# K and V projected directly behind GR, gates and RO behind the scores, bias loaded from ScalarE's queue, first loads in larger pieces

### What does this kernel compute?

```python
z = h @ w_in                                  # qa ka va | qr kr vr gr | ga gb
s = where(valid, q @ k.T * dh**-0.5 + bias, -inf); A = softmax(s) @ v
R = intra + cross                             # retention, per-head decay, rotary q and k
rn = head_group_norm(R) * silu(gr)
m = sigmoid(ga) * (A @ w_attn_out) + sigmoid(gb) * (rn @ w_ret_out)
x = x + rms_norm(m @ w_o)
x = x + rms_norm(square(relu(rms_norm(x) @ w_ff_up)) @ w_ff_down)
```

### What does the change do?

The stream and TensorE's order become KR, QQ, VR, GR, K, V, GB, RO, GA, AO. On the cores with many key rows the retention sums come between the halves of K; scores stand right behind V, and GB, RO and GA behind the scores. The bias is loaded by ScalarE's queue behind the retention sums, no longer by the weight queue. The first key rows come in one piece of 512 KB (two of 256 KB before), the first weight unit in two pieces of 512 KB (four of 256 KB before), and for 512 key rows the rest of the keys in pieces of 512 KB and 1 MB (three of 512 KB before). One more warm-up matmul is issued. PSUM banks are dealt anew. The memory of V is given to the stream only after AO.

```diff
-ORDER = ["KR", "QQ", "VR", "GR", "GB", "K", "RO", "GA", "V", "AO", "WO", "U0"] + ...
+ORDER = ["KR", "QQ", "VR", "GR", "K", "V", "GB", "RO", "GA", "AO", "WO", "U0"] + ...
...
+        if self.NK == SEQ:
+            self.pieces = [(0, 2, 0), (2, 4, 1), (4, 8, 2)]
...
                          (AT["V", 1] + 1, [("w_used", AT["V", 1] + 1)], hi + places)]
                 if TN == 4:
                     spare += [(AT["V", 1] + 1, [("k_tr", 1), ("scores_mm", PAIRS)], [kT]),
-                              (AT["V", 1] + 1, [("pv_mm", 1), ("v_away", 16)], [v])]
+                              (AT["AO", 1] + 1, [("pv_mm", 1), ("v_away", 16)], [v])]
...
-                for _ in range(4):
+                for _ in range(5):
...
                 narrow_rows("GR")
-                wide_rows("GB", own_tile, two)
+                k_pairs(0)
                 retention_sums()
                 if r.state:
                     state()
-                k_pairs(0)
                 k_pairs(1)
+                for i in range(TN):
+                    key_unit("V", 0, i)
                 rn_transposes(r.groups[0])
-                retention_out()
+                for i in range(TN):
+                    key_unit("V", 1, i)
                 for p in range(PAIRS):
                     scores(p)
+                k_own(1)
+                wide_rows("GB", own_tile, two)
+                retention_out()
                 wide_rows("GA", own_tile, two)
-                for i in range(TN):
-                    key_unit("V", 0, i)
                 for p in range(PAIRS):
                     p_transposes(p)
-                for i in range(TN):
-                    key_unit("V", 1, i)
-                k_own(5)
                 for p in range(PAIRS):
                     pv(p)
...
+            def bias():
+                act.wait_ge(sm("o"), 1)
+                act.dma_start(t["probs"][:], a["bias"]...).then_inc(sm("bias_in"), 16)
...
-                if not r.mixed and n == BIAS_BEFORE:
-                    sp.wait_ge(sm("o"), 1)
-                    sp.dma_start(t["probs"][:], a["bias"]...).then_inc(sm("bias_in"), 16)
                 weights(n)
...
-            first_keys(0)
+            sp.dma_start(common["x_all"][:, 0:X_FIRST], a["xk"][:, 0:X_FIRST]).then_inc(sm("xk_in0"), 16)
             sp.dma_start(common["gains"][:], ...)
             first_weights(0)
-            first_keys(1)
-            for j in range(1, 4):
-                first_weights(j)
+            first_weights(1)
```

More of the change, by code:

```diff
@@ L32 @@
         {f"U{i}": 4 for i in range(FFN)} | {f"D{i}": 4 for i in range(FFN)}
-ORDER = ["KR", "QQ", "VR", "GR", "GB", "K", "RO", "GA", "V", "AO", "WO", "U0"] + [x for i in range(FFN - 1) for x in (f"U{i + 1}", f"D{i}")] + [f"D{FFN - 1}"]
+ORDER = ["KR", "QQ", "VR", "GR", "K", "V", "GB", "RO", "GA", "AO", "WO", "U0"] + [x for i in range(FFN - 1) for x in (f"U{i + 1}", f"D{i}")] + [f"D{FFN - 1}"]
 STREAM = [(c, u) for c in ORDER for u in range(PARTS[c])]
@@ L36 @@
 AT = {c: n for n, c in enumerate(STREAM)}
-BIAS_BEFORE = AT["V", 0]
 HEAD_CHUNKS = ("QQ", "GR", "KR", "VR", "RO")
@@ L72, in __init__ @@
         self.x_first = min(KT, X_FIRST // self.NK)
-        self.pieces = {512: [(0, 1, (0,)), (1, 2, (1,))], 384: [(0, 2, (0, 1))], 256: [(0, 2, (0,)), (2, 4, (1,))], 128: [(0, 4, (0,)), (4, 8, (1,))],
-                       96: [(0, 2, (0,)), (2, 8, (0, 1))]}[self.NK]
-        self.pieces += [(j, j + 2, (2 + i,)) for i, j in enumerate(range(self.x_first, KT, 2))]
+        tail = (KT - self.x_first) // 2 if self.x_first < 4 else KT
+        self.pieces = [(0, self.x_first, 0)] + [(j, min(KT, j + tail), 1 + i) for i, j in enumerate(range(self.x_first, KT, tail))]
+        if self.NK == SEQ:
+            self.pieces = [(0, 2, 0), (2, 4, 1), (4, 8, 2)]
     def piece(self, j):
@@ L201, in layout @@
                 late(region(late_size))
-                spare = [(AT["AO", 1] + 1, [("scores_cache", 2)], [cache_k]),
+                spare = [(AT["RO", 1] + 1, [("scores_cache", 2)], [cache_k]),
                          (AT["AO", 1] + 1, [("pv_s", 1)], [cache_v])]
@@ L263, in landed @@
             s = slots[n][0]
-            return (sm("w_first3"), 16) if n == 0 else (sm(f"w_in{s}"), 16 * sum(x[0] == s for x in slots[1:n + 1]))
+            return (sm("w_first1"), 16) if n == 0 else (sm(f"w_in{s}"), 16 * sum(x[0] == s for x in slots[1:n + 1]))
         KEYED = ("KR", "VR", "K", "V")
@@ L278, in used @@
             return sm("w_used"), AT[c, PARTS[c] - 1] + 1
-        FOLDS = ["KR", "QQ", "VR", "GR", "GB", "K", "RO", "GA", "V", "AO", "WO"] + [f"U{i}" for i in range(FFN)] + [f"D{FFN - 1}"]
+        FOLDS = ["KR", "QQ", "VR", "GR", "K", "V", "GB", "RO", "GA", "AO", "WO"] + [f"U{i}" for i in range(FFN)] + [f"D{FFN - 1}"]
         def folded(c):
@@ L299, in last @@
             return r.groups[::-1].index(g) + 1
-        BANK = {("KR", "c"): 0, ("KR", "s"): 1, ("VR", "c"): 2, ("VR", "s"): 3, ("K", "c"): 0, ("K", "s"): 1, ("V", "c"): 2, ("V", "s"): 0,
[1 row of a table removed]
+        BANK = {("KR", "c"): 0, ("KR", "s"): 1, ("VR", "c"): 2, ("VR", "s"): 3, ("K", "c"): 1, ("K", "s"): 0, ("V", "c"): 6, ("V", "s"): 2,
[1 row of a table added]
                 ("GA", "c"): 3, ("GA", "s"): 1, ("AO", "s"): 2, ("WO", "c"): 5, ("WO", "s"): 1, ("D3", "c"): 6, ("D3", "s"): 7,
@@ L307, in build @@
         Q_COUNT = {"c": 1, "s": 3}
-        RN_BANK = {"c": 6, "s": 4}
+        RN_BANK = {"c": 7, "s": 4}
         AO_BANK = (6, 7)
@@ L415, in mixed_first @@
                         if u == 0:
-                            pe.wait_ge(sm(f"w_first{k}"), 16)
+                            pe.wait_ge(sm(f"w_first{k // 2}"), 16)
                         pe.wait_ge(sm("h_own"), r.piece(4 * u + k) + 1)
@@ L690, in mixed_k_transposes @@
                     pe.wait_ge(sm("s_rows"), 3) if g.split else pe.wait_ge(sm("K_out"), 1)
-                    out = take((2, 7)[i], (sm("kT"), i + 1))
+                    out = take((1, 0)[i], (sm("kT"), i + 1))
                     transposes(out, t[f"k_{g.name}"], g.rows, P, 2).then_inc(sm("k_tr"), 1)
@@ L828, in tensor_program @@
                 mixed_ret_scores()
-                group_by_group("GB", own_tile, two)
+                narrow_rows("K")
                 mixed_sums()
                 mixed_state()
-                narrow_rows("K")
+                mixed_k_transposes()
+                narrow_rows("V")
                 for g in r.groups:
                     rn_transposes(g)
-                retention_out()
-                mixed_k_transposes()
-                (c, s), ga, views = r.groups, {g.name: taken("GA", g) for g in r.groups}, []
-                one_group("GA", c, (0, 1), views, ga["c"], own_tile, two)
+                group_by_group("GB", own_tile, two)
                 mixed_scores_c()
                 mixed_scores_s()
-                one_group("GA", c, (2, 3), views, ga["c"], own_tile, two)
-                one_group("GA", s, range(4), views, ga["s"], own_tile, two)
-                narrow_rows("V")
+                retention_out()
+                group_by_group("GA", own_tile, two)
                 mixed_p_c()
@@ L966, in keys_hi @@
             def keys_hi(j):
-                for i in r.pieces[r.piece(j)][2]:
-                    act.wait_ge(sm(f"xk_in{i}"), 16)
+                act.wait_ge(sm(f"xk_in{r.piece(j)}"), 16)
                 act.activation(t["hT_hi"][:, j, :], t["xk"][:, j, :], copy, scale=t["gains"][:, 0, j:j + 1]).then_inc(sm("hT_hi"), 1)
@@ L1103, in v_rows @@
                 act.activation(t[c][:, i, :], bank[i][:], copy, scale=C(t, "krstd", every, i)).then_inc(sm(f"{c}_out"), 1)
+            def bias():
+                act.wait_ge(sm("o"), 1)
+                act.dma_start(t["probs"][:], a["bias"][:, 0:PAIRS * NK].rearrange("p (a k) -> p a k", a=PAIRS)).then_inc(sm("bias_in"), 16)
             def exp(p):
@@ L1166, in mixed_kd @@
                     act.activation(t["kd"][0:64, j, :], t["kr_s"][0:64, P * j:P * j + P], copy, scale=t["kdec"][0:64, j:j + 1]).then_inc(sm("kd"), 1)
-            later = [x for x in r.pieces if x[2][0] >= 2]
+            later = r.pieces[1:]
             def keys(i):
                 if i < len(later):
-                    j, e, (n,) = later[i]
+                    j, e, n = later[i]
                     act.dma_start(t["xk"][:, j:e, :], a["xk"][:, X_FIRST + NK * (j - r.x_first):X_FIRST + NK * (e - r.x_first)].rearrange("p (j n) -> p j n", j=e - j))\
                         .then_inc(sm(f"xk_in{n}"), 16)
+            act.preload_act_table(copy)
             if not r.mixed:
                 keys(0)
-            act.preload_act_table(copy)
             act.wait_ge(sm("gains_in"), 16)
@@ L1199, in scalar_program @@
                 tanh("GR", s, "sg_s", 256)
+                fold("K", 256)
+                rows_out("K", "k")
+                group_roots(c)
+                group_roots(s)
+                turned_out(0, "k_tr", "kT", 1)
+                turned_out(1, "k_tr", "kT", 0)
```

(69 more changed lines are left out.)

### What does the profiler show before the change?

How to read it: one execution, slowest core, us unless ns; L and a number is a source line. 1 busy time by engine, 2 the same in 40 slices (tenths; PEclk the granted TensorE clock), 3 DMA queues, 4 the chain that set the end, 5 groups by cost and what they waited for, 6 DMA issues and landing times.

```text
span 239.4 us, 2696 instructions; the slowest of 8 cores (216.9 to 239.4 us)
## 1 busy us (share of the span) xinstructions
PE 215.6 (90%) x1108; PEld 127.2 (53%) x1108; DVE 66.1 (28%) x112; ACT 58.7 (25%) x88; POOL 5.0 (2%) x13
## 2 busy tenths in 40 slices
PE   2789969999999999999999999885799999999870
PEld 2568843678887388885338887721233333332220
DVE  1165497387002840022793000111110101000011
ACT  3346506552534030305330233013100000000010
POOL 0000000000000010000000000500000000000000
PEclk9999997999999999999999999999799999999995
DMA  6999999999999549997999740999999999999911
GB/s 142 218 405 413 299 318 347 346 349 342 345 348 330 212 129 338 307 345 218 292 311 322 246 171 0 333 284 331 360 337 346 341 342 344 372 426 427 414 66 56
DMA packets 11812, 71.05 MB, mean 297 GB/s; under 512 B 1648, under 2 KB 1904, under 8 KB 3984
## 3 DMA queue, kind: packets, MB, share of 16 engines
q1 hardware_dynamic: 10944, 68.04, 82.6%
q10 hardware_dynamic: 432, 1.57, 2.4%
q0 software_dynamic: 416, 1.18, 1.8%
HBM read 70.14 MB, written 0.66 MB: 296 GB/s over the span
## 4 chain that ended last, share of the span: by engine, by line
PE 67%; DMA 20%; DVE 5%; ACT 3%; issue 2%; SPq 1%; ACTq 0%; DVEq 0%
PE bank L363 27%; DMA keys_w<-in_w_shared 12%; PE bank L593 6%; PE bank L598 6%; PE bank L594 6%; DMA x_all<-in_xk 5%; DMA first<-in_w_heads 3%; PE bank L572 3%; PE bank L577 3%; PE bank L573 3%; PE bank L456 2%; PE bank L433 2%; PE bank L405 2%; PE bank L656 1%; PE bank L613 1%
## 5 line engine op out<-in xcount | busy, mean ns | idle before, releaser
L363 PE MATMUL bank<-keys_w,keys_x_st_c 128*64 128x512 f32 x128 | 30.5, 623 | 0.8 <-DVE keys_x_st_c L1504 0.8
L593 PE MATMUL bank<-keys_hi,keys_hT_hi 128*128 128x512 f32 x64 | 25.7, 402 | 0.0
L594 PE MATMUL bank<-keys_hi,keys_hT_lo 128*128 128x512 f32 x64 | 25.1, 392 | 0.0
L363 PE MATMUL bank<-keys_w,keys_h_c 128*64 128x512 f32 x104 | 23.5, 596 | 1.6 <-DMA keys_w<-in_w_shared 1.0
L363 PEld LDWEIGHTS bank<-keys_w,keys_x_st_c 128*64 128x64 f32 x128 | 9.1, 143 | 18.2 <-issue 17.1
L598 PE MATMUL bank<-keys_lo,keys_hT_hi 128*128 128x512 f32 x64 | 17.3, 392 | 0.0
L363 PE MATMUL bank<-keys_w,keys_h_own 128*64 128x512 f32 x72 | 16.3, 603 | 0.0
L363 PEld LDWEIGHTS bank<-keys_w,keys_h_c 128*64 128x64 f32 x104 | 7.1, 136 | 16.9 <-issue 11.1
L1082 ACT ACTIVATE keys_h_c<-bank 128x512 f32<-128x512 f32 x4 | 2.4, 597 | 52.7 <-PE bank L456 52.7
L1528 DVE TENSOR_SCALAR keys_u_c<-bank 128x512 f32<-128x512 f32 x4 | 2.8, 692 | 43.4 <-PE bank L363 43.4
L964 ACT ACTIVATE keys_hi<-keys_w 128x2048 fp32r<-128x2048 f32 x5 | 9.5, 1906 | 18.3 <-PE bank L577 12.1
(11 more groups left out here) (159 smaller groups left out, 243.6 us busy)
## 6 DMA issues: line engine op xcount, KB each, us to landing
keys_w<-in_w_shared SPq DMA_DIRECT2D x40, 1024.0 KB, 21.6
keys_w<-in_w_heads SPq DMA_DIRECT2D x9, 1024.0 KB, 22.6
first<-in_w_shared SPq DMA_DIRECT2D x9, 1024.0 KB, 26.8
first<-in_w_heads SPq DMA_DIRECT2D x2, 1024.0 KB, 14.2
x_all<-in_xk ACTq DMA_DIRECT2D x3, 512.0 KB, 10.9
first<-in_w_heads SPq DMA_DIRECT2D x4, 256.0 KB, 8.7
keys_probs<-in_bias SPq DMA_DIRECT2D x1, 1024.0 KB, 5.8
keys_w<-in_w_shared SPq DMA_DIRECT2D x2, 512.0 KB, 26.6
```

What stands on the lines that cost most here:

```text
L363: ins = pe.matmul(out[at:at + g.M, :], stationary(g, k), w[:, i, N * q:N * q + N], start=first and u == 0 and (i == 0 or g.split), stop=en ...
L593: pe.matmul(out[:], t["hT_hi"][:, j, P * i:P * i + P], hi[:, k, :], start=j == 0, stop=False)
L594: pe.matmul(out[:], t["hT_lo"][:, j, P * i:P * i + P], hi[:, k, :], start=False, stop=False)
```

### How fast was the old version?

| | |
|---|---|
| time, median of 3 runs | 243.38 us (242.79 to 251.87) |
| the profiled execution's own time | 241.42 us |
| its span, slowest core (6) | 239.4 us |
| spans of cores 0 to 7 | 232.5, 219.4, 231.9, 230.5, 239.3, 220.3, 239.4, 216.9 us |
| PE, DVE, ACT busy on core 6 | 215.6 (90%), 66.1 (28%), 58.7 (25%) us |
| DMA on core 6 | 71.05 MB, mean 297 GB/s |
| GB/s in slices of 6 us, 78 to 150 us | 129 338 307 345 218 292 311 322 246 171 0 |
| GB/s from 150 us on | 333 284 331 360 337 346 341 342 344 372 426 427 414 66 56 |
| weight queue's wait for `o` ahead of the bias load | 10.0 us, once |
| transposes of the probabilities, between the halves of V | 1.75 us |
| TensorE's wait ahead of RO | 0.5 us |

### Did it help?

Run time went up by 2.0%.

| | before | after |
|---|---|---|
| ratio of the times, after to before | | 1.0204, 95% interval 1.0177 to 1.0231 |
| median of all runs | 243.38 us (3 runs, before the change was timed) | 248.5 us (10 runs) |
| the profiled execution's span, slowest core | 239.4 us | 245.4 us |
| spans of cores 4 and 6 | 239.3, 239.4 us | 244.9, 245.4 us |
| spans of their neighbours 5 and 7 | 220.3, 216.9 us | 214.2, 214.8 us |

When both kernels were timed together, the chip also gave a second, slower state to many runs of the kernel before (its plain median there is 252.02 us); so the ratio, and the times of the experiments where nothing else is said, are of undisturbed runs.

A forecast was written before the change was run, and what follows sets the result against it. TensorE and the weight stream together were taken to bound cores 4 and 6. V ends at 123 us, 1.6 of ten units stay missing, costing 4 us, less 1 from the neighbour: 3 us more, 246 us, range 240.5 to 250.

The forecast's parts named there:

- the gain at the start: Before V on the longest cores: larger first pieces land key rows sooner, less waiting and faster matmuls, 3 us in all.
- V's end from the reordering: V projection on TensorE: moving GB, RO, GA and the scores behind V ends it 22.2 us earlier, at 126.
- Ten units less are loaded when V ends: Weight stream at V's end: four GB, two RO, four GA give slots back only afterwards, so ten units less are loaded.
- What the missing units cost, less what the neighbour gives back: Weight stream after V: 1.6 missing units at 2.55 us cost 4 us; a lighter neighbour gives about 1 us back.
- From the landing to the end: Kernel's end: it hangs on units still to come when V returns its slots; last unit read as landing at 228.29 us.
- The way to the other side: Whole kernel: more stream slack than counted, TensorE keeps its pace, the start's 3 us and small waits come off: 239.5 us.

### Why the prediction had the cause, but half the size

The main cause of the measured 2.04% is the weight stream on the two cores with 512 key rows. It can only run ahead by its slots. With K and V back to back only four units are used between 77 and 126 us, so the stream moved 144 GB/s instead of 266 from 78 to 124 us on core 6, and ended 5.8 us later (236.55 instead of 230.72 us). With the order alone changed, and the first loads as before, the kernel took 247.7 to 248.5 us, where the kernel before took 241.5 to 243.3. With 3 MB of the late weights not loaded the changed kernel took 240.72 us, 2.6% less, while the same cut was worth 0.5% in the kernel before.

The step that failed is the gain at the start: 3 us were counted, about 0 came. Point by point:

- **V's end from the reordering: right.** The forecast was 22.2 us earlier, from the durations of GB, RO, GA, the scores and the transposes. It is 22.3 us (148.44 to 126.14).
- **Ten units less are loaded when V ends: right.** On core 6, 36 units had landed by V's end in the kernel before and 26 after the change. From V's end to the landing of the last half unit the kernel before took 82.3 us (148.44 to 230.72), the changed one 110.4 (126.14 to 236.55). That is 28.1 us more for ten units, 2.8 each, between the two prices of the forecast (3.04 while the neighbour streams, 2.55 at the end). With the four GB units put back in front of K, the ratio fell from 1.0204 to 1.0089.
- **The start's gain: wrong, and the one step that made the sum too small.** The step said that larger first pieces let the key rows land sooner and that V ends 3 us earlier by it. But TensorE was through with GR, the last projection ahead of the reordered part, at 77.25 us on core 6 where it had been 77.29, and at 76.62 instead of 75.94 on core 4. The last piece of key rows was used from 20.57 us instead of 21.12, half a microsecond sooner. It holds four of the eight parts, though, where it had held two, so ScalarE came to the last part at 23.99 instead of 22.27, and the row sums started 1.6 us later. The first product, too, started 2.2 us later (8.88 instead of 6.65), since the copy of the first weights had to wait for a piece of twice the bytes (until 8.20 instead of 5.97). The slower matmuls behind the row sums did go: the 32 matmuls that had taken 8.71 us on core 6, where the page showed a granted clock of 0.7 in that slice, took 7.02, and so gave back just the 1.6. On core 4, which had had no such dip (7.02 before as well), nothing was given back. With the first loads alone changed, in the old order, the kernel took 247.37 us beside 247.7 for the kernel before, both timed on an occasion on which both took some 5 us longer than elsewhere. Ahead of the result the row read was the wait before the row sums, 2.38 us; such a wait shrinks as well when the work before it ends later, and that is what it did.
- **What the missing units cost, less what the neighbour gives back: right once V's end is put right, by a little luck.** The shortfall was put at 1.6 units of 2.55 us, less 1 us for a neighbour that leaves the memory free sooner. With V's end at 126.1 and not 123 the stream starts 22.3 us sooner than before and makes up 7.3 units at 3.04 us, so 2.7 are missing, 6.8 us at 2.55 each; less 1 that is 5.8. Measured were 5.8. On the way the difference was larger, 6.9 to 7.9 us for the units that landed between 171 and 192 us in the kernel before, and shrank at the end, where later units fall into the time in which core 7 is done: it moved 23 GB/s from 205 to 210 us, where it had still moved 153 before.
- **From the landing to the end: one to one, as forecast.** The last half unit landed 5.8 us later, TensorE finished with it 5.7 later (231.97 and 237.70), and the span grew by 6.0. The forecast had one reading wrong here, without harm to its sum: what landed at 228.25 us in the kernel before was the unit ahead of the last. The last half came at 230.72.

The neighbours' share agrees with the Trainium skill, HBM Reference, section Specifications (TRN2): two cores of a domain share its bandwidth, each gets about 358 GB/s when both stream and one alone about 425. This case's trace of the changed kernel shows 336 GB/s on core 6 while core 7 moves 344 (180 to 190 us), and 424 when core 7 is down to 19 GB/s (205 to 228 us).

So the sum had one term wrong, the 3 us of the start; without it the same steps give 5.8 us. It forecast 3 us more; the two profiled executions differ by 6.0 us, and many runs by 2.04% or 5 us. The time of 248.5 us lies in the range given, but within 2% was called the likeliest and it ended just over. The way to the other side, in which TensorE keeps its small gains, began and did not last: on core 6 it was 1.6 us ahead of the kernel before at 155 us (154.96 instead of 156.54), 0.2 us at 196, and then fell to the stream's pace.

What stays open: the six units of RO and GA behind V were not moved back one by one, so their share, the 0.89% that stayed with GB put back, is a remainder and no measurement of its own. The bias on ScalarE's queue and V's slot were not tried alone; the order alone carried them along. The trace leaves them little room. The bias came while the stream stood still anyway (250 GB/s in the slice at 92 us, then 1), and from 129 to 233 us, when V's slot could matter, the stream moved at least 304 GB/s in every slice. Why the profiled executions differ by 1 us more than the runs was not followed.

### What carries over to other kernels?

Where weights stream through a ring of slots, count the units that are used before the longest stretch of work that uses few: the ring must hold the stream over that stretch. Reordering compute to hide latency also reorders when slots come back; two slow consumers side by side held the stream up for longer here than the same two with quick ones between them. A deeper ring was not tried. Price it as units missing at the end of the stretch, times the time of one unit, and compare landings of the same load: the one that the chain of waits names need not be the last. Before a wait is booked as a gain, look whether what is in front of it gets later: larger first pieces delayed the first product, a larger last piece left more to do behind its landing, and the sum was zero.

### What did the runs show of the hardware?

- Loading 3 MB less near the end is worth five times as much on one side of the balance as on the other (2.6% against 0.5%), although both kernels show TensorE busy for 90% and 89% of the span. The busy share did not tell which of the two binds; the count of short waits for units in the last 35 us did (10 against 2).
- A wait of half a microsecond per unit costs more than itself: core 6 began units at 206.32, 208.87 and 211.26 us, 2.47 us apart in the mean, with waits of 0.61 and 0.46 us shown ahead of the second and third. In a row without waits the next one began after 1.71 us (205.78 to 207.49 in the kernel before). So a wait that showed as 0.54 us cost 0.76. From 196 us on the waits add up to 5.1 us where they had been 1.0, 4.1 more, but TensorE went from 0.2 us ahead of the kernel before to 5.7 behind.
